# Two norms of the second block: sum inside the key job, memory output with the tokens on the partitions

## Chip, cores and metric

The kernel runs on one core of one Trainium2 chip. The metric is the device time of one execution in microseconds (us). Times of instructions are counted from the start of the profiled execution's span. TensorE is the matmul engine (PE in rows; PEld is its weight load), VectorE is DVE, ScalarE is ACT, GpSimd is POOL. A bank is one of eight accumulation banks of 128 partitions x 512 f32 columns.

## What is computed

The reference is a transformer block pair on 256 tokens and 1024 features, in float32, each with two layers. Only the second pair is touched. Its layer reads, cut to the part around the change:

```python
merged = gates[:, :, 0] * br_a + gates[:, :, 1] * br_b + gates[:, :, 2] * br_c
x = x + rmsnorm(merged @ w_out[l], norm_mix_post[l])          # "p1"
h = rmsnorm(x, norm_mem_pre[l])                               # "n2"
mem_n = rmsnorm(mem, norm_memkv[l])
x = x + rmsnorm(memory_cross_attention(h, mem_n, w_mq[l], w_mkv[l], w_mo[l]),
                norm_mem_post[l])                             # "p2"
h = rmsnorm(x, norm_ffn_pre[l])                               # "n3"
u = h @ w_up[l]
```

`rmsnorm(x, g)` is `x * rsqrt(mean(x*x) + eps) * g` with the mean over the 1024 features of a token. The cross attention has 4 heads of 128 features over 256 memory rows, and its output `o` (256 x 512) is multiplied by `w_mo` (512 x 1024).

## The kernel before, in words

**Layout.** Activations lie with the features on the partitions: X, Y and SQ are 8 tiles of 128 features x 256 tokens. A sum over features is therefore a sum over tiles (on VectorE and GpSimd) and then over partitions (a matmul of the squares with ones).

**Precision.** A product is three matmuls: high part of the weights with the high and with the low part of the data, and low part of the weights with the high part of the data.

**Weights.** All weights come as one stream of chunks of 128 x 1536 f32 in the order of use. SyncE loads a chunk into one of 5 raw buffers; ScalarE rounds it into one of 4 high buffers (`split_hi`, line 639), VectorE subtracts the low part (`split_lo`, line 650), which frees the raw buffer; TensorE frees the split buffers when it has used the chunk (`free_split`). `THREE_AHEAD` (line 832) names jobs at which the splits run three chunks ahead, otherwise it is two.

**Order.** One list `order_b` (line 1797 on), written out by hand, is walked by every engine's program. An entry ("job", name) is a matrix product on TensorE with its evacuation on ScalarE or VectorE. The part that matters, for each of the two layers, is: out0 to out3 (mixing output), mk0a (keys of the first memory head), norm and spread of p1, mk0b, the fronts of n2, mq0, mq1, mk1, the scores and softmax weights of the heads, mv (memory values), mem_turn 2 and 3 (transposes of the softmax weights), mem_values 0 to 3, mo0 to mo3 (memory output, 2 x 128 features each), norm and spread of p2, the fronts of n3, ua0 and ub0.

**A norm of an output, p1, p2 or p3.** ScalarE squares the bank (`scalar_y`, line 2207) and copies it times the gain into Y. GpSimd adds three pairs of squares (`pool_norm`), VectorE the rest (`vector_adds`). TensorE's `tensor_norm` (line 897) runs fillers, waits for `sq_sum` and multiplies with ones (line 904); ScalarE takes the root, VectorE the reciprocal; TensorE's `tensor_spread` (line 909) runs fillers, waits for the factor and spreads it over the partitions (line 916). VectorE multiplies Y by it and adds it to X (`vector_post`, lines 2433 and 2435). Then ScalarE makes x_hi (line 929), VectorE x_lo (line 961), and `first_products` (line 726) of mq0 or ua0 uses them row by row: first the products with x_hi for the job and one tile of the next job, then those with x_lo.

**Fillers.** `keep_busy` (line 719) issues matmuls on zeros (line 722) whose result nobody reads; `WAITS` (line 724) says how many stand ahead of each wait.

**Banks.** `Plan` gives the jobs the bank used longest ago, from three banks or, for names in its last argument, from six; `start_use` waits until the former user's data is out. The four values of mem_values go to four banks, each copied into `mem_o_hi` and `mem_o_lo` by `scalar_memo` and `vector_memo`.

**Mean of the next norm.** n3's squares are made from X by ScalarE (line 955), added by GpSimd and VectorE, and TensorE takes the mean (`tensor_mean`, line 969) behind ub0.

Of the kernel before, what the change touches and what calls it, by code (L numbers as in the profile page):

```python
# [8 lines left out]
F32 = mybir.dt.float32  # L9
# [6 lines left out]
P = 128  # L16
DM = 1024
# [208 lines left out]
def second_jobs(stream):  # L226
# [42 lines left out]
    for i in range(4):  # L269
        job(f"mo{i}", "w_mo_2", "memo", cols(i * T, 2), even(MEM_H))  # L270
# [132 lines left out]
def transformer(nc, known, stream_a, jobs_a, stream_b, jobs_b, const_at,  # L403
                x_in, mem_in, pos_in, w_a, w_b, gains_a, gains_b, consts, out):
    ctx = ExitStack()
    with ctx:
# [175 lines left out]
        memo_bank = [out_bank, score_bank[0], score_bank[1], turn_bank[0]]  # L582
# [13 lines left out]
        class Plan:  # L596
# [3 lines left out]
            def __init__(self, number, s, stream, jobs, uses, operands, wide_ring):  # L600
# [11 lines left out]
                self.of_pool = set()  # L612
                self.hi_ahead, self.lo_ahead, self.pool_ahead = 0, 0, 0
# [28 lines left out]
        def split_lo(pl, dve, l, upto):  # L642

            s = pl.s
            while pl.lo_next < min(upto + 1, pl.stream.chunks):
                c = pl.lo_next
                n = pl.stream.used[c]
                if c not in pl.of_pool:
                    dve.wait_ge(*s.at(l, "weights_hi", c))
                    nc.vector.tensor_tensor(wlo[c % SPLIT][:, 0:n], raw[c % RAW][:, 0:n],  # L650
                                            whi[c % SPLIT][:, 0:n].bitcast(F32), ALU.subtract).then_inc(*s.mark("raw_free", c))
                pl.lo_next += 1

# [70 lines left out]
        WAITS = {"p1_sum": 3, "p1_factor": 3, "p2_sum": 7, "p2_factor": 3, "ua0": 7, "p3_sum": 7, "p3_factor": 3, "q0": 7}  # L724
# [50 lines left out]
        def products(pl, pe, l, name):  # L775
# [10 lines left out]
            for t, tile in enumerate(job.tiles):  # L786
                if name in GROUPS.values() and t == 0:
                    continue
                for k, (slot, c, o, rows, width) in enumerate(tile):
# [24 lines left out]
                    else:  # L814
                        for m in range(QT):
# [7 lines left out]
                            first = False  # L823
                    if o + width == pl.stream.used[c]:
# [7 lines left out]
        THREE_AHEAD = ("mb3", "out1", "out2", "mo0", "mo1", "mo2", "mo3")  # L832
# [24 lines left out]
        def square_mark(tag, pair):  # L857

            branch = {"p1": "out", "p2": "mo", "p3": "down"}.get(tag)
# [953 lines left out]
        for i in range(4):  # L1813
# [6 lines left out]
                    ("job", "mk0a"), ("mem_keys", "mk0a"), ("adds", "p1"), ("chunks", (ahead + 1, ahead + 1)), ("norm", "p1"),  # L1820
# [5 lines left out]
                    ("mem_turn", 2), ("mem_turn", 3)] + [("mem_values", h) for h in range(MEM_H)]  # L1826
        order_b += [("root_table", "mo")] + [("job", f"mo{i}") for i in range(4)] + [("norm", "p2"), ("spread", "p2")]
# [21 lines left out]
        def free_b(name):  # L1849
# [16 lines left out]
            if name.startswith("out") or name.startswith("mo") or name.startswith("down"):  # L1866
                return ("y_scaled", name)
# [9 lines left out]
        for kind, name in order_b:  # L1877
# [6 lines left out]
            elif kind == "job" and name not in WIDE:  # L1884
# [6 lines left out]
            "merged": (XH, XL, lambda k: ("merged_lo", k // 2)), "memo": (OMH, OML, lambda k: ("memo_lo", k)),  # L1891
            "h": (HH2, HL2, lambda k: ("hidden_lo", k))}, ("ua", "ub", "ma", "mb", "mc", "mq"))
# [255 lines left out]
        def tensor_mem_values(pe, l, h):  # L2148
# [6 lines left out]
            if h in (1, 2):  # L2155
                pe.wait_ge(*s.at(l, "map_exp", h + 1))
            for kt in range(QT):
                ins = nc.tensor.matmul(memo_bank[h][:, 0:T], MVB[:, kt, h * MEM_D:(h + 1) * MEM_D], PTM[h % 2][:, kt, :],
# [3 lines left out]
        def tensor_b(pe, l):  # L2162
# [4 lines left out]
            for kind, name in order_b:  # L2167
                if kind == "norm":
# [7 lines left out]
                elif kind == "job" and name in first_of_b:  # L2176
                    first_products(pl, pe, l, name, first_of_b[name])
                elif kind == "job":
# [21 lines left out]
                elif kind == "mem_values":  # L2200
                    tensor_mem_values(pe, l, name)
                    if name == MEM_H - 1:
                        for c, h in enumerate((1, 2, 0)):
                            ring_free[BANKS + c] = s.at(l, "memo_lo", h)
            free_split(pl, pe.drain())

        def scalar_y(pl, act, l, name):
# [5 lines left out]
            g = {"o": "norm_mix_post_2", "m": "norm_mem_post_2", "d": "norm_ffn_post_2"}[name[0]]  # L2213
# [7 lines left out]
        def scalar_memo(act, l, h):  # L2221
            s = B
            act.wait_ge(*s.at(l, "map_heads", h))
# [580 lines left out]
```

## Time and profile before

| what | us |
|---|---|
| median of 3 runs (1664.87 to 1665.67) | 1665.5 |
| profiled execution, its time | 1666.97 |
| profiled execution, its span | 1665.2 |
| TensorE busy | 1623.3 (97%) |
| TensorE's weight load busy | 1574.5 (95%) |
| VectorE busy | 1208.7 (73%) |
| ScalarE busy | 899.1 (54%) |
| GpSimd busy | 120.1 (7%) |

The busy time of TensorE includes the fillers, and a matmul's end is modelled, so that neighbours overlap: the distance between starts is the real pitch. The second block's two layers begin near 700 and 1180 us. A chain of waits is the work that ended last, followed back from the end.

### The profile page before, as it was taken

The page shows a single profiled execution, that of the slowest core. Times are in us where ns is not written, and L with a number is a line of the kernel's source. Part 1 is how long each engine was busy: PE and PEld are TensorE (multiplying, and loading weights), DVE is VectorE, ACT ScalarE, POOL GpSimd, SP SyncE. Part 2 cuts the span into 40 slices and gives each one's busy share as a digit, 9 for nine tenths or more (in the row PEclk, how much of TensorE's full clock was granted, in tenths as well). Part 3 has the DMA queues.
Part 4 walks back from the last instruction along what each step waited for, and adds up shares of the span by engine and source line. Part 5 has one row for each costly group of instructions (what it writes and reads, how often), then busy time and mean ns, then how long its engine had stood idle before and what let it go on. Part 6 is the DMA issues. An engine that isn't in the chain of part 4 may idle for free.

```text
span 1665.2 us, 31856 instructions
## 1 busy us (share of the span) xinstructions
PE 1623.3 (97%) x13566; PEld 1574.5 (95%) x13566; DVE 1208.7 (73%) x1785; ACT 899.1 (54%) x1378; POOL 120.1 (7%) x72
## 2 busy tenths in 40 slices
PE   9988999999999999999999999999899999999997
PEld 9977999999879999999999999999899999999997
DVE  5887777647976777387768868983677768779963
ACT  5576544444775444554545765544435546755552
POOL 2010000020110000210000220001100001020000
PEclk9999999999999999999999999999999999999999
DMA  8222555543215655555345435655364346345550
GB/s 292 98 77 97 200 198 189 193 180 142 96 54 194 209 191 192 200 197 198 129 153 176 164 122 184 215 179 171 111 233 171 134 156 209 133 140 203 186 209 30
DMA packets 53598, 275.03 MB, mean 165 GB/s; under 512 B 6480, under 2 KB 7376, under 8 KB 53328
## 3 DMA queue, kind: packets, MB, share of 16 engines
q1 hardware_dynamic: 53312, 271.94, 46.9%
q8 instruction: 107, 1.75, 0.4%
q10 hardware_dynamic: 144, 1.05, 0.2%
q14 instruction: 35, 0.29, 0.1%
HBM read 271.13 MB, written 1.05 MB: 163 GB/s over the span
## 4 chain that ended last, share of the span: by engine, by line
PE 81%; DVE 12%; ACT 4%; issue 2%; DMA 0%; SPq 0%; ACTq 0%; DVEq 0%
PE bank L810 17%; PE bank L813 17%; PE bank L812 17%; PE scores L810 3%; PE scores L813 3%; PE scores L812 3%; DVE weights_lo L650 3%; PE heads L810 2%; PE heads L813 2%; PE heads L812 2%; ACT probs L1232 1%; PE heads L1974 1%; DVE x_lo L961 1%; PE scores L819 1%; PE scores L822 1%
## 5 line engine op out<-in xcount | busy, mean ns | idle before, releaser
L650 DVE TENSOR_TENSOR weights_lo<-raw,weights_hi 128x1536 fp32r<-128x1536 f32 (+2 forms) x344 | 586.2, 1721 | 224.5 <-ACT weights_hi L639 223.8
L639 ACT ACTIVATE weights_hi<-raw 128x1536 fp32r<-128x1536 f32 (+5 forms) x352 | 500.4, 1441 | 167.0 <-PE bank L813 74.1
L810 PE MATMUL bank<-x_hi,weights_lo 128*128 128x256 f32 (+1 forms) x1524 | 424.6, 279 | 0.3 <-DVE weights_lo L650 0.3
L812 PE MATMUL bank<-x_lo,weights_hi 128*128 128x256 f32 (+1 forms) x1524 | 422.0, 277 | 0.0
L813 PE MATMUL bank<-x_hi,weights_hi 128*128 128x256 f32 (+1 forms) x1524 | 422.0, 277 | 0.0
L810 PEld LDWEIGHTS bank<-x_hi,weights_lo 128*128 128x128 f32 (+1 forms) x1524 | 284.9, 187 | 3.5 <-issue 2.7
L813 PEld LDWEIGHTS bank<-x_hi,weights_hi 128*128 128x128 f32 (+1 forms) x1524 | 284.7, 187 | 0.0
L812 PEld LDWEIGHTS bank<-x_lo,weights_hi 128*128 128x128 f32 (+1 forms) x1524 | 284.6, 187 | 0.0
L810 PE MATMUL bank<-hidden_hi,weights_lo 128*128 128x256 f32 x692 | 191.5, 277 | 2.1 <-DVE hidden_lo L2287 2.1
L812 PE MATMUL bank<-hidden_lo,weights_hi 128*128 128x256 f32 x692 | 191.0, 276 | 0.0
L813 PE MATMUL bank<-hidden_hi,weights_hi 128*128 128x256 f32 x692 | 191.0, 276 | 0.0
L810 PEld LDWEIGHTS bank<-hidden_hi,weights_lo 128*128 128x128 f32 x692 | 129.9, 188 | 2.6 <-DVE hidden_lo L2287 2.4
L812 PEld LDWEIGHTS bank<-hidden_lo,weights_hi 128*128 128x128 f32 x692 | 129.9, 188 | 0.0
L813 PEld LDWEIGHTS bank<-hidden_hi,weights_hi 128*128 128x128 f32 x692 | 129.9, 188 | 0.0
L810 PE MATMUL scores<-x_hi,weights_lo 128*128 128x256 f32 x448 | 123.9, 277 | 0.0
L812 PE MATMUL scores<-x_lo,weights_hi 128*128 128x256 f32 x448 | 123.8, 276 | 0.0
L813 PE MATMUL scores<-x_hi,weights_hi 128*128 128x256 f32 x448 | 123.8, 276 | 0.0
L871 POOL TENSOR_TENSOR squares<-squares 128x512 f32<-128x512 f32 x28 | 50.1, 1788 | 961.1 <-ACT squares L2214 790.9
L810 PEld LDWEIGHTS scores<-x_hi,weights_lo 128*128 128x128 f32 x448 | 84.2, 188 | 0.0
L813 PEld LDWEIGHTS scores<-x_hi,weights_hi 128*128 128x128 f32 x448 | 84.1, 188 | 0.0
L812 PEld LDWEIGHTS scores<-x_lo,weights_hi 128*128 128x128 f32 x448 | 84.1, 188 | 0.0
L1232 ACT ACTIVATE probs<-scores,row,head_factor 128x256 f32<-128x256 f32 x80 | 44.1, 564 | 38.0 <-DVE row L1198 34.3
(433 smaller groups left out, 3481.7 us busy)
## 6 DMA issues: line engine op xcount, KB each, us to landing
raw<-in_w_b SPq DMA_DIRECT2D x202, 768.0 KB, 4.2
raw<-in_w_a SPq DMA_DIRECT2D x120, 768.0 KB, 4.2
raw<-in_w_a SPq DMA_DIRECT2D x16, 512.0 KB, 3.5
raw<-in_w_a SPq DMA_DIRECT2D x2, 736.0 KB, 8.4
raw<-in_w_a SPq DMA_DIRECT2D x2, 672.0 KB, 7.1
x<-in_x SPq DMA_DIRECT2D x2, 512.0 KB, 5.4
mem<-in_mem ACTq DMA_DIRECT2D x1, 1024.0 KB, 8.7
raw<-in_w_b SPq DMA_DIRECT2D x2, 512.0 KB, 4.7
```

The lines of the kernel that those rows point to most:

```text
L639: nc.scalar.activation(whi[c % SPLIT][:, 0:n], raw[c % RAW][:, 0:n], ACT.Copy).then_inc(*s.mark("weights_hi", c))
L650: nc.vector.tensor_tensor(wlo[c % SPLIT][:, 0:n], raw[c % RAW][:, 0:n], whi[c % SPLIT][:, 0:n].bitcast(F32), ALU.subtract).then_inc(*s.mar ...
L810: ins = nc.tensor.matmul(dst, wl, xh, start=start, stop=False, skip_group_check=skip)
L812: nc.tensor.matmul(dst, wh, xl, start=False, stop=False, skip_group_check=skip)
L813: ins = nc.tensor.matmul(dst, wh, xh, start=False, stop=stop, skip_group_check=skip)
L819: ins = nc.tensor.matmul(dst, xl, wh, start=first, stop=False, skip_group_check=True)
L822: ins = nc.tensor.matmul(dst, xh, wh, start=False, stop=last_k, skip_group_check=True)
L871: nc.gpsimd.tensor_tensor(sq[:, 0:2, :], sq[:, 0:2, :], sq[:, 2 * n:2 * n + 2, :], ALU.add).then_inc(*s.mark("sq_pairs", (tag, n)))
L961: nc.vector.scalar_tensor_tensor(out=XL[:, k, :], in0=X[:, k, :], scalar=gains(k), in1=XH[:, k, :].bitcast(F32), op0=ALU.mult, op1=ALU.sub ...
L1232: ins = nc.scalar.activation(PA[c][:, m, :], score_bank[c][:, m * T:(m + 1) * T], ACT.Exp, scale=f[:, m:m + 1], bias=ROW[:, r + m:r + m + ...
L1974: ins = nc.tensor.matmul(out_bank[rows, m * P:(m + 1) * P], VB[:, kt, f * DHD:(f + 1) * DHD], PTB[:, g * kts + kt, :], start=(n == 0), sto ...
```

## The change

The edits are these. (1) p1: `tensor_norm` is called by `products` inside mk0a, behind step k = 5 of 8, and no longer between the jobs; its fillers and those of the spread are 0; on ScalarE the split of chunk `ahead + 1` stands ahead of out3's squares; VectorE subtracts that chunk in two halves, one ahead of the adds and one behind; the copy of mk0a's result stands behind the root. (2) memory values: heads 0 and 1 share a bank, as do 2 and 3, with one copy for each pair; values 0 and 1 stand ahead of the transposes 2 and 3, values 2 and 3 behind mo0. (3) memory output: the weights of `mo` are laid out by head with 512 features a block, the data is the stationary operand, and the result has the tokens on the partitions, in four banks (2 token halves x 2 feature halves). The last job takes heads 2 and 3 bank by bank. (4) p2: squares are summed along the row in the activation itself, the factor is a value per partition and goes into the copies out of the banks, 16 transposes bring the result back, and one VectorE operation per tile multiplies by the gain and adds to X. The p2 fillers and those of ua0 are gone, as is p2 on GpSimd. (5) mk1 may use any of six banks. The split of chunk `last_chunk("mo3") + 3` stands behind ScalarE's copies, its low part behind the fronts of n3.

```diff
@@ second_jobs
-    for i in range(4):
-        job(f"mo{i}", "w_mo_2", "memo", cols(i * T, 2), even(MEM_H))
+    for i in range(MEM_H):
+        job(f"mo{i}", "w_mo_2", "memo", [[(0, PAIR)], [(PAIR, PAIR)]], [(i * MEM_D, MEM_D)], feature=False, slot=i)
@@ banks
-        memo_bank = [out_bank, score_bank[0], score_bank[1], turn_bank[0]]
+        memo_bank = [out_bank, score_bank[0]]
+        token_bank = {(0, 0): bank[0], (0, 1): bank[1], (1, 0): bank[2], (1, 1): score_bank[1]}
+        turned_back = [out_bank, score_bank[0], turn_bank[0], turn_bank[1]]
@@ split_lo
+                    a = n // 2 if c == pl.halved else 0
...
+        def split_lo_half(pl, dve, l, c):
+            dve.wait_ge(*pl.s.at(l, "weights_hi", c))
+            n = pl.stream.used[c] // 2
+            nc.vector.tensor_tensor(wlo[c % SPLIT][:, 0:n], raw[c % RAW][:, 0:n], whi[c % SPLIT][:, 0:n].bitcast(F32), ALU.subtract)
+            pl.halved = c
@@ fillers, products, splits
-        WAITS = {"p1_sum": 3, "p1_factor": 3, "p2_sum": 7, "p2_factor": 3, "ua0": 7, "p3_sum": 7, "p3_factor": 3, "q0": 7}
+        WAITS = {"p1_sum": 0, "p1_factor": 0,  "p3_sum": 7, "p3_factor": 3, "q0": 7}
...
+                    if (name, k) == ("mk0a", 5):
+                        tensor_norm(pl, pe, l, "p1")
...
-        THREE_AHEAD = ("mb3", "out1", "out2", "mo0", "mo1", "mo2", "mo3")
+        THREE_AHEAD = ("mb3", "out1", "out2", "mo0", "mo1")
@@ order_b
-                    ("job", "mk0a"), ("mem_keys", "mk0a"), ("adds", "p1"), ("chunks", (ahead + 1, ahead + 1)), ("norm", "p1"),
+                    ("job", "mk0a"), ("half", ahead + 1), ("adds", "p1"), ("chunks", (ahead + 1, ahead + 1)), ("norm", "p1"), ("mem_keys", "mk0a"),
...
-                    ("mem_turn", 2), ("mem_turn", 3)] + [("mem_values", h) for h in range(MEM_H)]
-        order_b += [("root_table", "mo")] + [("job", f"mo{i}") for i in range(4)] + [("norm", "p2"), ("spread", "p2")]
+                    ("mem_values", 0), ("mem_values", 1), ("mem_turn", 2), ("mem_turn", 3), ("job", "mo0"), ("mem_values", 2), ("mem_values", 3),
+                    ("root_table", "mo"), ("job", "mo1"), ("job", "mo2"), ("turned_norm", "p2")]
@@ the memory output on TensorE
+        def tensor_mo(pl, pe, l, name):
...
+            heads = (2, 3) if name == "mo2" else (int(name[2]),)
+            pe.wait_ge(*s.at(l, "memo_lo", heads[0] // 2))
+            if name == "mo2":
+                steps = [(h, m, n) for m in range(QT) for n in range(2) for h in heads]
+            else:
+                steps = [(heads[0], m, n) for n in range(2) for m in range(QT)]
...
+                ins = nc.tensor.matmul(dst[:, :], xl, wh, start=h == 0, stop=False, skip_group_check=True)
+                free_split(pl, ins)
+                nc.tensor.matmul(dst[:, :], xh, wl, start=False, stop=False, skip_group_check=True)
+                ins = nc.tensor.matmul(dst[:, :], xh, wh, start=False, stop=h == 3, skip_group_check=True)
+        def tensor_turned_norm(pl, pe, l, tag):
...
+                    ins = nc.tensor.transpose(turned_back[k // 2][:, k % 2 * T + m * P:k % 2 * T + (m + 1) * P], Y[:, 4 * m + k // 2, k % 2 * P:(k % 2 + 1) * P], ident)
...
+            ring_free[BANKS + 1] = s.at(l, "y_scaled", ("mo", 3))
+            ring_free[BANKS + 2] = s.at(l, "x_new", (tag, 1))
+            ring_free[BANKS] = s.at(l, "x_new", (tag, 3))
@@ the norm on ScalarE
+        def scalar_turned_norm(pl, act, l, tag):
...
+                    nc.scalar.activation(SQ[:, 2 * i:2 * i + 2, :], two(token_bank[m, n][:, :]), ACT.Square, accum_out=ROW[:, 16 + i:17 + i])\
...
+                nc.scalar.activation(ROW[:, 22 + m:23 + m], ROW[:, 20 + m:21 + m], ACT.Sqrt, scale=1.0 / DM, bias=eps_col).then_inc(*s.mark("norm_root", (tag, m)))
+            act.wait_ge(*s.at(l, "norm_factor", (tag, 1)))
+            for j in (2, 3):
+                nc.scalar.activation(Y[:, 4 + j, :], token_bank[1, 1][:, (j - 2) * T:(j - 1) * T], ACT.Copy, scale=ROW[:, 25:26])\
+                  .then_inc(*s.mark("y_scaled", ("mo", j)))
+            split_hi(pl, act, l, pl.last_chunk("mo3") + 3)
@@ the norm on VectorE
+        def vector_turned_norm(pl, dve, l, tag):
...
+                nc.vector.tensor_tensor(ROW[:, 20 + m:21 + m], ROW[:, 16 + 2 * m:17 + 2 * m], ROW[:, 17 + 2 * m:18 + 2 * m], ALU.add)\
...
+                nc.vector.reciprocal(ROW[:, 24 + m:25 + m], ROW[:, 22 + m:23 + m]).then_inc(*s.mark("norm_factor", (tag, m)))
...
+                for j in range(4 - 2 * m):
+                    nc.vector.tensor_scalar(Y[:, 4 * m + j, :], token_bank[m, j // 2][:, j % 2 * T:(j % 2 + 1) * T], ROW[:, 24 + m:25 + m], None, ALU.mult)\
+                      .then_inc(*s.mark("norm_n", ("scaled", m, j)))
...
+                nc.vector.scalar_tensor_tensor(out=X[:, k, :], in0=turned_back[k // 2][:, k % 2 * T:(k % 2 + 1) * T], scalar=gain_b("norm_mem_post_2", k),
+                                               in1=X[:, k, :], op0=ALU.mult, op1=ALU.add).then_inc(*s.mark("x_new", (tag, k)))
@@ scalar_y
-            if name == "out3":
-                split_hi(pl, act, l, pl.last_chunk(name) + 3)
```

## Rows read from the trace of the kernel before

**Rows 1.** The waits of TensorE between 905 and 1010 us: total, times, longest.

```profile
PE turned L969 <- DVE squares L895: 0.6, 1, 0.6
```

**Rows 2.** Timeline of TensorE, 928 to 932 us: start us, us, what.

```profile
928.46 0.83 PE L722 MATMUL bank<-quiet 128*128 128x128 f32 x6
929.12 0.50 PE L904 MATMUL bank<-const,squares 128*128 128x2 f32 x4
929.49 0.91 PE L722 MATMUL bank<-quiet 128*128 128x128 f32 x6
930.24 0.67 PE L916 MATMUL bank<-const,norm_factor 128*128 128x128 f32 x4
930.66 0.37 PE L810 MATMUL bank<-mem_hi,weights_lo 128*128 128x256 f32 x1
```

**Rows 3.** Timeline of TensorE, 981 to 990 us.

```profile
981.77 1.72 PE L722 MATMUL bank<-quiet 128*128 128x128 f32 x14
...
987.54 0.36 PE L751 MATMUL heads<-x_hi,weights_lo 128*128 128x256 f32 x1
...
989.56 0.38 PE L751 MATMUL heads<-x_hi,weights_lo 128*128 128x256 f32 x1 [0.36 <-ACT x_hi L929]
```

**Rows 4.** The chain of waits, 924 to 1004 us: start us, us, what.

```profile
981.97 0.61 ACT squares L2214
...
985.97 0.43 DVE y L2433
...
996.06 2.32 DVE weights_lo L650
...
999.96 0.61 PE turned L969 x4
```

**Rows 5.** Timeline of ScalarE, 925 to 930 us.

```profile
925.83 0.60 ACT L2214 ACTIVATE squares<-bank 128x512 f32<-128x512 f32 x1 [2.95 <-PE bank L813]
926.32 1.48 ACT L639 ACTIVATE weights_hi<-raw 128x1536 fp32r<-128x1536 f32 x1
...
929.66 0.26 ACT L854 ACTIVATE norm_root<-bank,row 128x4 f32<-128x4 f32 x1 [0.63 <-PE bank L904]
```

**Rows 6.** Timeline of VectorE, 926 to 931 us.

```profile
926.46 0.42 DVE L892 TENSOR_TENSOR squares<-squares 128x256 f32<-128x256 f32 x1 [1.59 <-ACT squares L2214]
...
927.83 1.76 DVE L650 TENSOR_TENSOR weights_lo<-raw,weights_hi 128x1536 fp32r<-128x1536 f32 x1 [0.49 <-ACT weights_hi L639]
...
930.94 0.42 DVE L2433 TENSOR_TENSOR y<-y,bank 128x256 f32<-128x256 f32 x1 [0.80 <-PE bank L916]
```

**Rows 7.** Timeline of TensorE, 965 to 971 us.

```profile
965.73 0.39 PE L822 MATMUL bank<-weights_hi,mem_hi 128*128 128x512 f32 x1
965.96 1.03 PE L2138 MATMUL turned<-const,probs_m 128*128 128x128 f32 x8
...
970.55 0.42 PE L810 MATMUL bank<-mem_o_hi,weights_lo 128*128 128x256 f32 x1
```

**Rows 8.** Timeline of VectorE at the end of mv.

```profile
966.16 0.69 DVE L843 COPY mem_v<-bank 128x512 f32<-128x512 f32 x1 [2.08 <-PE bank L822]
```

**Rows 9.** Groups by line and shape: busy us, mean ns of one, idle before.

```profile
L1005 DVE TENSOR_SCALAR dif_v<-bank,token_factor 128x256 f32<-128x256 f32 x8 | 3.5, 478 | 0.0
...
L2218 ACT ACTIVATE y<-bank,gains_b 128x256 f32<-128x256 f32 x48 | 20.0, 475 | 0.0
L2117 ACT ACTIVATION_READ_ACCUMULATOR probs_m<-scores,row,token_factor 128x1 f32 x16 | 3.2, 200 | 0.0
```

**Rows 10.** Timeline of VectorE, the split of x before ua0.

```profile
991.53 3.26 DVE L961 SCALAR_TENSOR_TENSOR x_lo<-x,gains_b,x_hi 128x256 fp32r<-128x256 f32 x8
```

**Rows 11.** Stretches: us, busy PE, PEld, DVE, ACT, POOL, granted clock, DMA share, GB/s.

```profile
42.00:48.00 6.00, 6.00 (x39) 6.00 (x40) 4.31 (x9) 1.58 (x2) 0.00 (x0) 0.72 0.26 74
981.00:988.00 7.00, 6.40 (x55) 6.05 (x54) 3.81 (x9) 2.42 (x6) 2.18 (x2) 1.00 0.46 162
...
1176.00:1184.00 8.00, 4.08 (x22) 4.08 (x23) 7.86 (x15) 6.06 (x13) 1.28 (x1) 0.57 0.00 0
```

More of the change, by code:

```diff
@@ L1883, in transformer @@
                 uses_b += [("mv", ("values_first", "mv")), ("mv_rest", ("values", "mv"))]
-            elif kind == "job" and name not in WIDE:
+            elif kind == "job" and name not in WIDE and not name.startswith("mo"):
                 uses_b.append((name, free_b(name)))
@@ L2167, in tensor_b @@
             for kind, name in order_b:
-                if kind == "norm":
+                if kind == "norm" and name != "p1":
                     tensor_norm(pl, pe, l, name)
@@ L2177, in tensor_b @@
                     first_products(pl, pe, l, name, first_of_b[name])
+                elif kind == "job" and name.startswith("mo"):
+                    tensor_mo(pl, pe, l, name)
                 elif kind == "job":
@@ L2201, in tensor_b @@
                     tensor_mem_values(pe, l, name)
-                    if name == MEM_H - 1:
-                        for c, h in enumerate((1, 2, 0)):
-                            ring_free[BANKS + c] = s.at(l, "memo_lo", h)
+                elif kind == "turned_norm":
+                    tensor_turned_norm(pl, pe, l, name)
             free_split(pl, pe.drain())
+        def tensor_mo(pl, pe, l, name):
+            s = pl.s
+            if name == "mo0":
+                for n in range(BANKS):
+                    pe.wait_ge(*ring_free[n])
+                pe.wait_ge(*s.at(l, "map_exp", 3))
+            heads = (2, 3) if name == "mo2" else (int(name[2]),)
[4 more added lines that the diff above has]
+                steps = [(heads[0], m, n) for n in range(2) for m in range(QT)]
+            place = {(h, n): pl.jobs[f"mo{h}"].tiles[n][0][1:] for h in heads for n in range(2)}
+            later = [place[h, n][0] for h, m, n in steps]
+            here = set()
+            for at, (h, m, n) in enumerate(steps):
+                c, o, rows, width = place[h, n]
+                if c not in here:
+                    pe.wait_ge(*s.at(l, *pl.raw_mark(c)))
+                    here.add(c)
+                dst, wh, wl = token_bank[m, n], whi[c % SPLIT][:, o:o + width], wlo[c % SPLIT][:, o:o + width]
+                xh, xl = OMH[:, h, m * P:(m + 1) * P], OML[:, h, m * P:(m + 1) * P]
+                ins = nc.tensor.matmul(dst[:, :], xl, wh, start=h == 0, stop=False, skip_group_check=True)
+                free_split(pl, ins)
+                nc.tensor.matmul(dst[:, :], xh, wl, start=False, stop=False, skip_group_check=True)
+                ins = nc.tensor.matmul(dst[:, :], xh, wh, start=False, stop=h == 3, skip_group_check=True)
+                if h == 3:
+                    ins.then_inc(*s.mark("filled", ("mo", m, n)))
+                if c not in later[at + 1:] and (h, n) == max(key for key, spot in place.items() if spot[0] == c):
+                    if o + width == pl.stream.used[c]:
+                        pl.unfreed = c
+            pl.chunk_at = c
@@ L2469, in vector_b @@
                     split_lo(pl, dve, l, name[0])
+                elif kind == "half":
+                    split_lo_half(pl, dve, l, name)
                 elif kind == "ffn_in":
```

86 lines of the change are left out of this document (62 added, 24 removed).

## The prediction

> **What bounds the kernel now.** I read first who TensorE waits for, around the first layer's two places that the change touches, then the timelines there, then the chain. Between 905 and 1010 us TensorE waits only three times, 0.6 us at most; one of them is at the mean before the feed-forward block [rows 1]. So the time is TensorE's queue, and it shrinks only where TensorE waits, or where it runs matmuls that do nothing: the fillers of line 722, which hide waits in the busy time. There are two such places in each of the two layers, and the rows of the second layer (near 1409 and 1463 us) repeat those of the first within 0.1 us.
>
> Place one, the norm p1 of the mixing output: from the first filler at 928.46 to mk0b at 930.66 are 2.20 us, in which the sum takes 0.37 (929.12 to 929.49) and the spread 0.42 (930.24 to 930.66) [rows 2]. Place two, the norm p2 of the memory output: mo's matmuls end at 981.77, the first product of ua0 starts at 987.54 and two rows later stalls until 989.56 [rows 3]. The chain of waits runs there through ScalarE and VectorE, not TensorE: square 981.97, scaling 985.97, a weight remainder behind the next norm's squares 996.06, and only at 999.96 TensorE again [rows 4].
>
> **Part 1: sum inside mk0a.** Removed: both sets of fillers. Moved: the sum to behind the sixth of eight steps of mk0a, the split of a weight chunk on ScalarE to before out3's squares, its remainder on VectorE in two halves around the adds, and the key copy behind the root. mk0a takes 24 matmuls of 0.117 (half the pitch of 512 columns below), so it starts near 928.46 - 2.8 = 925.65 and TensorE comes to the sum at 927.75. Is the sum ready? ScalarE can split the chunk once out3 has passed three quarters, some 924.4 to 925.9, so the square of out3 keeps its start of 925.83 [rows 5]. VectorE then does half a remainder, half of 1.76, say 0.9 [rows 6], from 925.92; the adds, which started at 926.46, start at 926.85 and end at 927.7, just in time. After the sum starts, the root starts 0.54 later (929.12 to 929.66 before) [rows 2, 5], so 928.29, ends 928.55, the reciprocal ends 928.8; the second half remainder ends 928.5 before it. mk0a with the sum in it ends at 928.87. The spread starts then and mk0b at 929.3 instead of 930.66: **1.35 us gained**. Bounds: 1.41 if nothing is waited for (2.20 less 0.79), and 0.5 if the half remainder delays the sum by its whole 0.9. I take 1.35, since each hand-over has its row. The first scaling followed the spread's start by 0.70 (930.24 to 930.94) [rows 2, 6] and does so again; mq0 waits for nothing before and has the same distances after. ScalarE's next chunk, whose buffer is now freed only by mk0b's first matmul, lies beside mk0b.
>
> **Part 2: memory values and mo.** The 96 matmuls of 256 columns become 48 of 512. The pitch of 512 columns is 0.23 (965.73 to 965.96) [rows 7] against 0.115 for 256, so mo's work stays 11 us: nothing. Fewer and wider copies to mem_o on ScalarE and VectorE cost less work, but mo0 now waits for a 512-column pair. What was no wait before becomes two. (a) Values 0 stand directly behind mv and need its copies, of which VectorE's runs from 966.16 to 966.85 [rows 8]; before, the transposes of the last two heads (1.03) covered it exactly [rows 7]. Idle 0.95. (b) Values 0 and 1 then run 1.9 (half of some 3.7 between the transposes' end near 967.0 and mo0 at 970.55) to 968.85; copy 0.60 and remainder 0.69 of 512 columns with hand-overs end at 970.3, while the transposes cover until 969.8. Idle 0.5. Values 2 and 3 lie between mo0 and mo1 and cover the second pair. So mo ends **1.5 us later**, at 983.3 by the old clock. Bounds: 1.0 to 2.0.
>
> **Part 3: factor in the copies, transposes back.** I count from the end of the last mo matmul (981.94 before, 0.03 ahead of the square). mo2 fills the four banks at -4.1, -2.7, -1.4 and 0 (six matmuls of 0.23 each). For tokens 0 to 127 squares, sum, root and factor are done at -1.3; VectorE's four scaled copies of 256 columns cost 0.48 each, 0.44 apart [rows 9], until +0.5. Last square 0.03 to 0.72, with 0.2 of it for reading the accumulator [rows 9]; add, root, reciprocal until 1.44; two scaled copies on VectorE until 2.4 and two on ScalarE (0.475 each [rows 9]) until 2.37. TensorE's 16 transposes (8 took 1.03 [rows 7], so 2.0 in all) lie in its wait, the last eight behind those copies; the first pair is readable at 2.5. VectorE's eight fused updates of X, each like the scaling of 0.43 at 985.97 [rows 4] and 0.4 apart like x_lo (eight in 3.26) [rows 10], end at 2.9, 3.3, ... 5.7. ScalarE has put a chunk's split of 1.48 behind its copies, until 3.7 [rows 5]; x_hi(0) is there at 4.15. ua0 takes ub0's bank too, which is free when the fourth update is done, 4.1 and a hand-over. So ua0 starts at 4.2, and at 0.69 us a row it never catches ScalarE at 0.42 (48 such copies in 20.0 us [rows 9]). Before it started at 5.6 and lost 0.6 in the stall: 6.2. **2.05 gained**; with part 2 the net is 0.55. Bounds for the whole tail: 1.0 (every hand-over of the ten in it 0.1 dearer) to 2.5.
>
> **Part 4: the wait at the mean.** VectorE ended x_lo and waited for the chunk's split, so that its remainder began at 996.06 [rows 4], 14.1 on this clock. Now ScalarE's squares start when x_hi is done, at 7.0, and VectorE ends x_lo (3.26) at 9.0. It then has one weight remainder more than before (it was done during mo), so two of up to 2.3 beside GpSimd, and three adds: 14.5 to 14.9. TensorE comes to the mean at 15.35. Before, it came at 17.4 and waited until 18.0. **0.6 gained**, 0 to 0.6. Behind it TensorE is the bound, the weight loads have room (their share of the DMA engines was 0.46 between 981 and 988 [rows 11]), and GpSimd has lost p2's adds altogether.
>
> **Sum.** 1.35 - 1.5 + 2.05 + 0.6 = 2.5 us per layer, 5.0 for two. The profiled execution had a span of 1665.2 and a time of 1666.97, 1.5 above the median of 1665.5; the sum is a difference, so it goes onto the median: **1660.5 us**.
>
> **The clock.** The fillers also kept TensorE's activity up. Between 981 and 988, with them, the granted clock stayed at 1.00 (2.4 GHz); between 1176 and 1184, behind an idle time of 5 us, it averaged 0.57; and between 42 and 48, where the records show TensorE busy throughout but the matmuls before had only two columns, 0.72 [rows 11]. At the half level (1.2 GHz) that is 0.28 x 6 = 1.7 us lost in one fall, 0.43 x 8 = 3.4 in the longer. The new tail has 4.2 us with about 2 us of transposes in it and no filler, between these cases. The Trainium skill (TensorE: Matmul & The Clock Gate, "Part 1: The HAM clock gate") says that the clock falls to half after an idle stretch and that what comes next starts cold; taken strictly it would have each of the two tails followed by a fall, 1660.5 + 3.4 = 1663.9. The trace agrees for the 5 us of idling and does not decide for this mixture.
>
> **The rivals.**
> 1. The clock falls behind one tail (1662.2) or both (1663.9). For it: the removed fillers. Against it: the transposes, in the middle of the wait. Chance 0.25.
> 2. Place two gives nothing: the ten hand-overs of part 3 and the waits (a) and (b) are at their dear ends, and only p1 counts: 1665.5 - 2.7 = 1662.8. It may lose another 0.5 per layer, 1663.8. Chance 0.13.
> 3. The gain is real but another engine takes it back, VectorE with its extra remainder at the mean or in the feed-forward block, where it is busiest: 1665.0. Against it: VectorE is 3 us earlier there. Chance 0.07.
> 4. Slower: the long fall of 1176 to 1184, behind each tail. Price 3.4 a layer, 6.8 in all: 1660.5 + 6.8 = 1667.3; with rival 2 on top 1669.6. It decides from 2.5 us lost per layer on. Against it: 16 transposes lie where there were 5 us of nothing. Chance 0.05.
>
> My forecast, all four parts as worked out within their bounds (1659.0 to 1662.0), has 0.50.
>
> **How the numbers follow.** About 0.2% (3.3 us, below 1662.2) is what a measurement of this kernel can tell from no change. Faster by more: the forecast's 0.50 and nearly half of rival 1, 0.10: 0.60. Within: the rest of rival 1, rivals 2 and 3, and part of 4: 0.36. Slower by more: 0.04. The range that leaves out 2 in 10 reaches from 1658.8, the good ends, to 1664.4, past rivals 1 and 2.
>
> **What would show it.** mk0b starts 0.8 to 0.9 us behind the end of mk0a, without a filler. values 0 start near 1.0 us after mv, mo0 after a second wait. ua0 starts some 4.2 us after mo2 and runs without a stall, and TensorE's wait on VectorE's squares is gone. Wrong would be: a wait at the sum inside mk0a, ua0 later than 5 us, the updates of X further than 0.45 apart, or a granted clock below 1 behind a tail.

## The result and the profile after

| kernel | median us | runs | ratio to before, 95% interval |
|---|---|---|---|
| before | 1665.6 | 4 (1664.9 to 1665.8) | |
| after | 1655.2 | 4 (1654.1 to 1658.8) | 0.9943 [0.9929, 0.9956] |

The change is 10.3 us faster where 5.0 were forecast, and the time lies below the range. The profiled execution of after has a span of 1653.8 us and a time of 1655.5.

I first measured how far apart the same landmarks lie in both traces. Each value is a difference of two starts: "keys" runs from the first matmul of mk0a to the first of mk1, "output" from the last matmul of mv to the last of the memory output, "behind it" from there to the last matmul of down3, "turn" from there to VectorE's first work on the scores of the next layer. The first row runs from the start of the span to the same work in the second block's first layer.

| stretch, us | before | after | forecast | measured |
|---|---|---|---|---|
| first block and start of the second | 793.30 | 791.45 | 0 | -1.85 |
| keys, layer 0 / 1 | 20.99 / 21.13 | 19.90 / 19.96 | -1.35 | -1.09 / -1.17 |
| output, layer 0 / 1 | 15.93 / 15.92 | 17.53 / 17.45 | +1.5 | +1.60 / +1.53 |
| behind it, layer 0 / 1 | 189.49 / 189.30 | 186.85 / 186.90 | -2.65 | -2.64 / -2.40 |
| turn from layer 0 to 1 | 103.83 | 98.89 | 0 | -4.94 |

In this pair of traces the four parts of the change did what the forecast says of them, within 0.3 us each: 4.2 us of gain for both layers. Over the traces of the experiments below it is less. "Behind it" took 188.87 to 189.49 us in before, e1, e3 and e7, where its code is the same (mean 189.12), and 186.81 to 187.36 in after, e2, e4 and e8 (mean 186.97); that is 2.15 a layer, and with 1.05 for "keys" and -1.53 for "output" the parts gain some 1.7 a layer, 3.3 in all. As much again in this pair, 4.9 us, is won once, in a stretch that the diff doesn't touch, and 1.85 in the first block. The rest of the 11.4 us between the two spans, 0.5, is in the stretches between.

What happens at the turn is the first row of TensorE's waits over the whole of the kernel before, which the forecast doesn't use:

```profile
PE bank L722 <- DVE y L2433: 5.0, 1, 5.0
PE bank L819 <- DVE dif_v L1005: 3.1, 2, 1.6
```

One wait of 5.0 us, at a filler. The timeline of TensorE in the kernel before shows its place, between the factor of p3 and the next layer's first query projection q0:

```profile
1174.25 0.66 PE L916 MATMUL bank<-const,norm_factor 128*128 128x128 f32 x4
1179.92 3.34 PE L722 MATMUL bank<-quiet 128*128 128x128 f32 x14 [5.01 <-DVE y L2433]
1182.93 0.45 PE L751 MATMUL bank<-x_hi,weights_lo 128*128 128x256 f32 x1
```

The same place after:

```profile
1170.27 0.67 PE L929 MATMUL bank<-const,norm_factor 128*128 128x128 f32 x4
1171.05 1.82 PE L733 MATMUL bank<-quiet 128*128 128x128 f32 x14
1172.62 0.37 PE L762 MATMUL bank<-x_hi,weights_lo 128*128 128x256 f32 x1
...
1174.57 0.39 PE L762 MATMUL bank<-x_hi,weights_lo 128*128 128x256 f32 x1 [0.32 <-ACT x_hi L942]
```

From the spread of the factor to the first product there are 8.68 us before and 2.35 after. Before, TensorE had the factor spread into a bank and then asked for q0's bank, which was the same one: `start_use` waits until VectorE has used the factor for its last tile (line 2433), and the fillers, which are meant to bridge a wait, stand behind that wait. They then run at half clock, 3.34 us instead of some 1.6. ScalarE's row says that the data had long been there:

```profile
1175.86 0.51 ACT L929 ACTIVATE x_hi<-x,gains_b 128x256 fp32r<-128x256 f32 x1 [1.93 <-DVE x L2435]
```

The bank plan gives narrow uses the three plain banks in turn, oldest first, over the whole layer. The change takes six uses out of that sequence (the memory output's four jobs, p2's sum and factor) and lets mk1 have any of six banks. Worked through the list of uses: before, p3's factor and q0 both get bank 0; after, the factor gets bank 2 and q0 bank 0. The six uses that go away are two full turns of three banks and move nothing: without them, but with mk1 on three banks, both get bank 0 again. So it is mk1's freedom alone that shifts the rotation by the layer's end; e1 and e2 below test this.

The waits of TensorE after, over the whole kernel; the 5.0 is gone, and the last two shown are new:

```profile
PE bank L830 <- DVE dif_v L1018: 3.1, 2, 1.6
...
PE heads L2264 <- DVE y L2305: 2.1, 2, 1.1
...
PE bank L762 <- DVE x L2310: 1.9, 2, 1.0
```

TensorE after at the two places of the change. p1, answering to [rows 2]: no filler, the sum inside mk0a, the spread, mk0b.

```profile
925.54 0.28 PE L821 MATMUL bank<-mem_hi,weights_lo 128*128 128x256 f32 x1
926.04 0.58 PE L917 MATMUL bank<-const,squares 128*128 128x2 f32 x4
926.48 0.36 PE L821 MATMUL bank<-mem_hi,weights_lo 128*128 128x256 f32 x1
...
927.28 0.68 PE L929 MATMUL bank<-const,norm_factor 128*128 128x128 f32 x4
927.91 0.38 PE L821 MATMUL bank<-mem_hi,weights_lo 128*128 128x256 f32 x1
```

The values and the output, answering to [rows 7] and [rows 3]: the two waits in front of the output, and two more in the tail.

```profile
962.79 0.40 PE L833 MATMUL bank<-weights_hi,mem_hi 128*128 128x512 f32 x1
964.08 1.97 PE L2171 MATMUL heads<-probs_tm,mem_v 128*128 128x256 f32 x8 [0.89 <-DVE mem_v L856]
965.88 1.04 PE L2151 MATMUL turned<-const,probs_m 128*128 128x128 f32 x8
967.75 0.47 PE L2244 MATMUL bank<-weights_hi,mem_o_lo 128*128 128x512 f32 x1 [0.83 <-DVE mem_o_lo L2333]
...
980.32 0.39 PE L2247 MATMUL scores<-weights_hi,mem_o_hi 128*128 128x512 f32 x1
...
982.73 0.44 PE L2264 MATMUL heads<-const,y 128*128 128x128 f32 x2 [1.07 <-DVE y L2305]
...
984.97 0.36 PE L762 MATMUL bank<-x_hi,weights_lo 128*128 128x256 f32 x1 [0.97 <-DVE x L2310]
```

And the granted clock in both tails, answering to [rows 11] (columns as there):

```profile
980.00:984.00 4.00, 2.93 (x20) 2.00 (x18) 3.09 (x9) 2.86 (x7) 0.00 (x0) 1.00 0.28 118
984.00:988.00 4.00, 3.03 (x26) 3.06 (x27) 4.00 (x12) 4.00 (x10) 0.00 (x0) 1.00 0.02 4
...
1454.00:1458.00 4.00, 2.68 (x19) 1.79 (x17) 3.10 (x10) 3.04 (x6) 0.00 (x0) 1.00 0.21 86
1458.00:1462.00 4.00, 3.28 (x28) 3.31 (x29) 4.00 (x11) 4.00 (x11) 0.00 (x0) 1.00 0.01 2
```

TensorE is idle for a quarter of these 8 us and works at the full 2.4 GHz all the same. The 1.85 us of the first block are of another kind: before, the clock averaged 0.72 from 42 to 48 us [rows 11] and 1.00 from 145 to 151; after it is the other way round, although the code there is the same. The traces have two or three falls of the clock in that stretch, near 43, 146 and 386 us, whatever the kernel, and it took between 790.96 and 795.62 us over all traces of this study. So a difference of 1 to 2 us between two single times says little here, and the stretches of the traces say more.

### The profile page after: what moved, and what is told of

Same layout as the page of the kernel before. It is cut to its first block, busy times and chain, and to the rows that moved or that the text cites. A ratio compares the mean times of both kernels' runs of the same rounds, so it can differ in the third digit from the quotient of the medians.

```text
span 1653.8 us, 31520 instructions
## 1 busy us (share of the span) xinstructions
PE 1612.7 (98%) x13394; PEld 1559.0 (94%) x13394; DVE 1207.2 (73%) x1793; ACT 895.5 (54%) x1372; POOL 116.7 (7%) x66
## 3 DMA queue, kind: packets, MB, share of 16 engines
q10 hardware_dynamic: 144, 1.05, 0.2%
HBM read 271.13 MB, written 1.05 MB: 165 GB/s over the span
## 4 chain that ended last, share of the span: by engine, by line
PE 83%; DVE 11%; ACT 3%; issue 2%; POOL 0%; ACTq 0%; DVEq 0%; POOLq 0%
PE bank L821 16%; PE bank L824 16%; PE bank L823 16%; PE scores L821 4%; PE scores L824 3%; PE scores L823 3%; DVE weights_lo L654 2%; PE heads L821 2%; PE heads L824 2%; PE heads L823 2%; ACT probs L1245 1%; PE heads L1987 1%; DVE x_lo L974 1%; PE bank L733 1%; PE bank L762 1%
## 5 line engine op out<-in xcount | busy, mean ns | idle before, releaser
L821 PE MATMUL bank<-x_hi,weights_lo 128*128 128x256 f32 (+1 forms) x1498 | 417.2, 279 | 0.0
L823 PE MATMUL bank<-x_lo,weights_hi 128*128 128x256 f32 (+1 forms) x1498 | 414.7, 277 | 0.0
L824 PE MATMUL bank<-x_hi,weights_hi 128*128 128x256 f32 (+1 forms) x1498 | 414.6, 277 | 0.0
L821 PEld LDWEIGHTS bank<-x_hi,weights_lo 128*128 128x128 f32 (+1 forms) x1498 | 279.9, 187 | 3.1 <-issue 2.7
L823 PEld LDWEIGHTS bank<-x_lo,weights_hi 128*128 128x128 f32 (+1 forms) x1498 | 279.8, 187 | 0.0
L824 PEld LDWEIGHTS bank<-x_hi,weights_hi 128*128 128x128 f32 (+1 forms) x1498 | 279.8, 187 | 0.0
L821 PE MATMUL heads<-x_hi,weights_lo 128*128 128x256 f32 x250 | 69.3, 277 | 0.4 <-DVE weights_lo L654 0.4
```

The costliest lines, as they stand in the source:

```text
L821: ins = nc.tensor.matmul(dst, wl, xh, start=start, stop=False, skip_group_check=skip)
L823: nc.tensor.matmul(dst, wh, xl, start=False, stop=False, skip_group_check=skip)
L824: ins = nc.tensor.matmul(dst, wh, xh, start=False, stop=stop, skip_group_check=skip)
```

## The experiments

The kernel before was run beside each group on the same chip: 1666.0 us for e1 to e4, 1666.4 for e5 to e8, 1666.5 for e9 and e10. Theory A is the bank rotation.

### One word put into the kernel before, one taken out of after

e1 is before with mk1 allowed in six banks, and e2 is after without that:

```diff
-            ... ("ua", "ub", "ma", "mb", "mc", "mq"))
+            ... ("ua", "ub", "ma", "mb", "mc", "mq", "mk1"))
```

> The kernel before with one word added: mk1 may use any of six banks. Theory A (the surplus of the gain is a bank: before, q0 of the second layer is given the bank that p3's factor still holds, so TensorE waits 5.0 us for VectorE's last scaling and its clock falls; one narrow use fewer turns the ring, and p3's factor then lies on another bank): 1665.6 - 5.0 = 1660.6 us, the wait of 5.0 us at q0 is gone. Rival B (the surplus comes from the two changed norms, which are worth twice what I worked out, or from the clock by chance): 1665.6 us, within 0.7.

> The changed kernel with mk1 back on three banks, which gives p3's factor and q0 the same bank again. Theory A: 1655.2 + 5.0 = 1660.2 us, the wait of 5 us at q0 of the second layer is back. Rival B: 1655.2 us.

| run | median us | ratio | turn, us |
|---|---|---|---|
| e1 | 1659.8 | 0.9958 [0.9946, 0.9970] | 98.91 |
| e2 | 1663.3 | 0.9981 [0.9972, 0.9991] | 104.30 |

The waits of TensorE in e1, whole kernel, from the first row:

```profile
PE bank L819 <- DVE dif_v L1005: 3.1, 2, 1.6
```

and in e2:

```profile
PE bank L733 <- DVE y L2540: 5.0, 1, 5.0
```

One word removes the 5.0 us wait from the old kernel, and its removal brings the wait back into the new one, with everything else in place. This settles theory A. How much the turn is worth varies. With the wait in it, it took 103.83 us in before, 104.30 in e2 and 105.57 in e3 (below); in every trace without the wait it took 98.9 to 99.0. In e3 the clock fell later, and more products ran in the slow time. So the wait costs 4.9 to 6.7 us, and the 4.9 of the first table is the low end. The times agree: by the medians e1 is 6.2 us faster than before (7.0 by the ratio), and after, run again as e4, is 6.1 faster than e2. Part of e1's gain may be the first block, 2.3 us shorter in its one trace. e2 keeps the four parts: the stretches of its two layers add up to 4.0 us of gain, and its turn is 0.5 longer than before's, so its trace leaves 3.5 where the times say 2.7 (3.2 by the ratio).

### Part 1 alone

e3 is before with only the change of p1 (sum in mk0a, halved remainder, no fillers, splits moved), and the banks as before. e4 is after once more.

> The kernel before with part 1 alone (sum inside mk0a, no fillers, two half remainders). The order of bank uses stays. Theory A: the traces show mk1 2.94 us earlier where the start of mk0a is 1.86 earlier, so 1.1 us per layer, 2.3 in all: 1663.3 us. Rival B (the norms are worth double): 1661 us or less.

> The changed kernel unchanged, as the control on the same chip: 1655.2 us by both theories. Early in the span (before 700 us, where nothing is changed) its profile shows by where the granted clock falls how much of a difference is chance: up to 1.9 us in the two traces so far.

e3 took 1664.8 us, ratio 0.9990 [0.9980, 0.9999], with 19.94 and 19.95 us for "keys" instead of 20.99 and 21.13. Part 1 is worth 1.05 and 1.18 us a layer by itself, what it is worth in after. The time shows less than twice that, 1.2 us by the medians and 1.7 by the ratio. e4: 1657.2 us, ratio 0.9943 [0.9930, 0.9956], the same as the first time.

### What the halved remainder bought

e8 is after with the remainder left whole:

```diff
-                    ("job", "mk0a"), ("half", ahead + 1), ("adds", "p1"), ...
+                    ("job", "mk0a"), ("chunks", (ahead + 1, ahead + 1)), ("adds", "p1"), ...
```

> The kernel after with VectorE's remainder of the next key chunk left whole and ahead of the two additions of the first norm, as it stood before the change. Theory 1 (the place of the sum among VectorE's work is what the halving bought): the sum over the partitions waits 0.8 to 1.0 us longer, and the stretch from the first matmul of the first key job to the first of the second goes from 19.9 to 20.7 us in each layer; the time is 1.2 to 1.8 us above after's. Theory 2 (the place of the sum inside the job is what counts, and the other work of the job covers the wait): the stretch stays at 19.9 to 20.1 us.

```profile
PE bank L917 <- DVE squares L908: 0.9, 1, 0.9
```

The sum inside mk0a waits 0.9 us (TensorE's waits in e8, 920 to 932 us), and "keys" takes 20.75 us in each layer instead of 19.90 and 19.96. The one run took 1659.0. Without the halving, the place inside the job keeps only 0.3 us of 1.1.

### The wait and the fillers behind it

e7 is before without q0's fillers, so that the 5.0 us wait stands alone:

```diff
-        WAITS = {..., "p3_factor": 3, "q0": 7}
+        WAITS = {..., "p3_factor": 3, "q0": 0}
```

> The kernel before, with the seven matmul fillers ahead of the first query projection left out; the bank that the projection asks for still waits 5.0 us for the last block's norm. Before, the fillers ran after that wait, at half clock, 3.34 us. Theory A (the wait for the bank delays the layer's turn, and the fillers behind it cost their 3.3 us, part of which the clock takes back): the wait stays at about 5.0 us, the stretch from the last lower projection to the next layer's first scores goes from 103.8 to 101.5 to 103 us, so the time falls by 1 to 2.3 us and not by the 4.9 of the change. Theory B (the fillers keep the clock, the wait costs nothing of its own): without them the clock stays low for longer and the stretch grows beyond 104 us.

```profile
1178.05 0.58 PE L751 MATMUL bank<-x_hi,weights_lo 128*128 128x256 f32 x1 [5.01 <-DVE y L2433]
1178.43 0.41 PE L754 MATMUL bank<-x_hi,weights_hi 128*128 128x256 f32 x1
```

The turn is 102.48 us: 1.35 less than before, 3.6 more than after. The products now run in the slow time themselves, 0.21 us apart instead of 0.115. The timed ratio is 0.9992 [0.9983, 1.0001], 1.3 us, which its interval does not quite part from nothing. The turns with the wait and with fillers differ by as much among themselves (103.83 to 105.57), so one trace gives no firm price for the fillers: 1.4 us beside before, up to 3.1 beside e3. The wait for the bank and the slow clock behind it stay without them. The start of the first product, counted from the last of down3, differs by 6.3 us between before (11.79) and after (5.45); the change wins 4.9, since with the earlier start two stalls appear, at x_hi and at x_lo:

```profile
PE bank L774 <- DVE x_lo L974: 0.6, 1, 0.6
PE bank L762 <- ACT x_hi L942: 0.3, 1, 0.3
```

(TensorE's waits after, 1168 to 1272 us). The other 0.5 was not followed up.

### The new waits in front of the output

e5 puts work in front of both:

```diff
-                    ("mem_values", 0), ("mem_values", 1), ("mem_turn", 2), ("mem_turn", 3), ("job", "mo0"), ("mem_values", 2), ("mem_values", 3),
+                    ("mem_turn", 2), ("mem_turn", 3), ("mem_values", 0), ("mem_values", 1), ("mem_values", 2), ("mem_values", 3), ("job", "mo0"),
```

> The kernel after with TensorE's order between the memory keys and the memory output changed: both turns first, then the four groups of values, then the output's matmuls. In the trace of after, TensorE waits 0.9 us at the turned weights (for mem_v) and 0.8 us at the first output matmul (for mem_o_lo). Theory 1 (both waits are only a matter of order, and work of TensorE can stand in front of them): the stretch from the last key matmul to the last output matmul goes from 17.5 to 15.9 us in each layer, nothing comes back behind it, and the span falls by 3.3 us: about 1653.9 us beside the 1657.2 that after took on this chip. Theory 2 (the chain through VectorE's lower halves sets the end, and the wait moves to the mean of the next norm): the stretch falls as much, and the stretch behind it grows from 186.9 by 1 to 1.6 us; the time stays at 1656.5 to 1657.2 us.

e6 adds two edits in the tail: the chunk's split leaves the place between ScalarE's copies and x_hi, and the first pair of transposes goes to the bank that ub0 asks for.

```diff
-        turned_back = [out_bank, score_bank[0], turn_bank[0], turn_bank[1]]
+        turned_back = [score_bank[0], out_bank, turn_bank[0], turn_bank[1]]
...
-            split_hi(pl, act, l, pl.last_chunk("mo3") + 3)
```

> The kernel of the order experiment with two more edits in the tail of the second block: the upper half of the new stream is split by ScalarE ahead of the squares' half and not in between, and the banks of the transposes back are given out so that the first one freed is the one the next upper projection asks for. Theory 1 (the start of the upper projection after the tail is what the layer waits for): it starts up to 0.8 us sooner after the last output matmul, 3.4 to 3.9 us instead of 4.4, and the time falls by up to 1.6 us below the order experiment. Theory 2 (the sum of the third norm, which comes through VectorE and GpSimd, is the limit): the gain is lost in a wait at that sum or at its factor, and the time is that of the order experiment within 0.6 us.

| run | median us | ratio | output, layer 0 / 1 | behind it, layer 0 / 1 |
|---|---|---|---|---|
| e5 | 1656.0 | 0.9943 [0.9930, 0.9955] | 16.34 / 16.25 | 187.02 / 188.43 |
| e6 | 1653.6 | 0.9932 [0.9919, 0.9944] | 16.25 / 16.25 | 186.82 / 188.06 |

The output's stretch fell by 1.2 us in each layer and not by the 1.6 I expected, because mo0 still waits:

```profile
PE bank L2244 <- DVE mem_o_lo L2333: 0.4, 1, 0.4
```

(e5, 960 to 975 us). In layer 0 nothing of it came back behind (187.02 and 186.82 beside 186.85). In layer 1, 1.2 to 1.5 us did, and neither of my two theories has the reason. It is the clock. Stretches of e5 from the second layer's tail:

```profile
1453.66:1457.66 4.00, 1.95 (x15) 1.23 (x13) 3.09 (x10) 3.54 (x8) 0.00 (x0) 0.94 0.01 2
1456.00:1458.00 2.00, 1.03 (x8) 0.82 (x7) 2.00 (x6) 2.00 (x4) 0.00 (x0) 0.79 0.02 4
1458.00:1460.00 2.00, 2.00 (x11) 2.00 (x11) 2.00 (x6) 2.00 (x6) 0.00 (x0) 0.50 0.00 0
1460.00:1462.00 2.00, 2.00 (x17) 2.00 (x17) 2.00 (x6) 2.00 (x5) 0.58 (x1) 0.85 0.00 0
```

TensorE is busy for 1.95 of 4 us, and then 11 matmuls instead of 20 fit into two microseconds, at 1.2 GHz. e6 has the same, 0.50 from 1458 to 1460; the first layer's tail, with the same instructions, stays at 1.00 in both. The order of e5 is not the reason either. After has the same stretch in its tail, as have e2, e4 and e8, and none of their eight tails lost the clock. After:

```profile
1454.72:1458.72 4.00, 1.96 (x14) 1.23 (x13) 3.10 (x10) 3.54 (x8) 0.00 (x0) 1.00 0.03 13
```

The two edits that e6 adds gave 0.2 us behind the output in its undisturbed layer (186.82 beside e5's 187.02), and nothing when e6 was run again (187.00 and 187.01 in e10): no gain of theirs is shown.

### Fillers against the fall of the clock

e9 is e6 with seven small matmuls ahead of the second half of the transposes back and three ahead of the upper projection; e10 is e6 again.

```diff
             for m in range(QT):
+                for n in range(7 if m else 0):
+                    nc.tensor.matmul(turn_bank[1][:, T + P:T + 2 * P], QUIET[:, 0:1].to_broadcast([P, P]), QUIET[:, 0:1].to_broadcast([P, P]), start=True, stop=True, skip_group_check=True)
...
-        WAITS = {"p1_sum": 0, "p1_factor": 0,  "p3_sum": 7, "p3_factor": 3, "q0": 7}
+        WAITS = {"p1_sum": 0, "p1_factor": 0, "ua0": 3, "p3_sum": 7, "p3_factor": 3, "q0": 7}
```

> The kernel of the order, split and banks experiment (e6) with seven small bf16 matmuls of TensorE ahead of the second half of the transposes back, where it waits 1.1 us for the scaled tokens, and three ahead of the upper projection. In e6's trace the granted clock fell to half behind the second layer's tail, from about 1456.6 to 1460.2 us, which the first layer's did not, and the stretch behind it is 188.06 instead of 186.82 us. Theory 1 (the two waits of 1.1 and 0.4 us in the tail let the clock go, and it is TensorE's own idle time that does it): the fillers lie in the waits and cost nothing, the clock stays at 1.00 in both tails, both stretches are 186.8 to 187.0, and the time is 1.0 to 1.3 us below e6's. Theory 2 (where the clock falls is chance of where the stage lies, and fillers of this size do not hold it): the clock falls behind one of the tails as often as in e6, and the time is e6's within 0.5 us, or up to 0.6 more where the fillers delay the projection.

> The kernel e6 once more, beside e9, to see what repeats. Theory 1 (the fall of the clock behind the second tail belongs to this order of work): it is there again, with 188.0 to 188.5 us behind the second layer's output instead of 186.8. Theory 2 (chance): the clock stays at 1.00 in both tails or falls in the other one, and the time differs from e6's 1653.6 by up to 1.5 us for that alone.

| run | median us | ratio | behind it, layer 0 / 1 | clock in the tails |
|---|---|---|---|---|
| e9 | 1656.1 | 0.9937 [0.9924, 0.9950] | 187.11 / 187.32 | 1.00 / 1.00 |
| e10 | 1654.8 | 0.9931 [0.9918, 0.9944] | 187.00 / 187.01 | 1.00 / 1.00 |

Layer 1's tail in e9, 1457 to 1461 us (TensorE busy throughout), and the same place of the tail in e10:

```profile
1457.00:1461.00 4.00, 4.00 (x37) 3.91 (x35) 2.82 (x9) 2.38 (x7) 0.00 (x0) 1.00 0.00 0
```

```profile
1454.00:1456.00 2.00, 0.93 (x8) 0.71 (x8) 1.46 (x6) 1.13 (x3) 0.00 (x0) 1.00 0.00 0
```

e10 answers its question: the same program kept the clock this time, so the fall is chance, in two of the six tails of e5, e6 and e10 and in two of fourteen with those of after, e2, e4 and e8. With the fillers it did not come in two tails, which are too few to show that they prevent it. They are not free: 0.1 us in layer 0 and 0.3 in layer 1. At 1.2 to 1.5 us for a fall that comes two times in fourteen, what they could save is an estimated 0.2 a tail, no more than they cost, and e9's times are not better. I leave them out.

The fastest version by its times is thus e6: 1653.6 and 1654.8 us, ratios 0.9932 and 0.9931, against 0.9943 for after both times. The intervals of the two kernels overlap; the 1.2 us a layer that TensorE saves in front of the output stands in every trace with this order (e5, e6, e9 and e10).

## Why the prediction was wrong

**The step that failed** is the one in "What bounds the kernel now" that lets the time shrink at "two such places in each of the two layers" only. The sum therefore has four terms, for p1 and the memory output, and none for edit (5), mk1 in six banks: that edit stood at nothing without a reason. The runs put 4.9 to 6.7 us in its place: the 5.0 us wait for a bank at the turn between the layers, and the slow clock behind it, are gone with that edit alone (e1) and back without it (e2). The bank plan should have been followed to the layer's end. The forecast and all four rivals have their times at 1660.5 or above, because none looked past the mean of n3. Two readings would have caught it. The argument rests on the waits of TensorE between 905 and 1010 us [rows 1]; the whole kernel's first row is the 5.0 us at line 722. And the stretch 1176 to 1184 was on my table, quoted as "an idle time of 5 us" to price a slow clock [rows 11], without the question what ended it, and whether the change moves that.

**Part 1** was forecast at 1.35 and gave 1.09 and 1.17, 1.05 and 1.18 alone (e3). mk0b, at which the forecast counted the gain, starts 0.89 and 0.74 us sooner behind mk0a's start; some 0.2 to 0.4 more came by mk1's start and was not followed up. The sum starts 2.27 us behind mk0a's start (2.10 forecast), without a wait in TensorE's rows. It costs 0.44 instead of 0.37, and the spread 0.63 (927.28 to 927.91) instead of 0.42. Both now stand between other products and not behind fillers; that this is the reason was not tested. That the halved remainder carries it was right (e8); the bound of 0.5 for the case without it was near the 0.3 measured.

**Part 2** was forecast at -1.5 and gave -1.60 and -1.53. Wait (a) measured 0.89 for 0.95, wait (b) 0.83 for 0.5. Both are matters of order, as e5 shows: 1.2 of the 1.6 us can be had back.

**Part 3** was forecast at 2.05. From the last output matmul to the first product with x_lo, there are 12.11 us before and 10.19 after: 1.92. The upper projection starts 4.65 behind the start of that last matmul, some 4.4 behind its end, where 4.2 was forecast. The updates of X come at 983.21, 984.00 and 984.78 for two each, the 0.4 apart that the forecast took; it caught no stall behind its start, as forecast.

**Part 4**, 0.6: from the last output matmul to the mean are 18.30 us before and 15.85 after, 2.45 in all, so 0.53 beyond part 3. TensorE's wait at the mean is gone. Over all traces parts 3 and 4 together gave 2.15 instead of the 2.65 of the sum, and this pair 2.64 and 2.40: which of the two was oversized is open. The reserve is thin for a reason that I had not seen, see the last section: with e6's faster tail, 0.2 us of waiting is back at this place.

**The rivals.** Rival 1, a clock that falls behind the tails, did not come in after's traces (eight tails of after, its repeat, e2 and e8 at 1.00), yet it did in e5 and e6, at 1.2 to 1.5 us where it was priced at 1.7. The section of the Trainium skill cited with it (TensorE: Matmul & The Clock Gate, "Part 1: The HAM clock gate") has the clock fall after an idle stretch. The forecast read that as a fall behind each tail; the traces do not bear this reading out, with two falls in fourteen tails, whose single waits are 1.1 us at most. Rival 3 is refuted, since nothing was taken back in "behind it". Rival 4 did not come: no run showed a long fall behind a tail. Rival 2 is refuted by the same stretch: with the output's 1.5 to 1.6 taken off, place two nets 1.0 and 0.9 us a layer in this pair, and some 0.6 over all traces, about half of the 1.15 forecast. That the change gained more than forecast in spite of this is luck: the wait that went away was in nobody's sum.

## What to carry to other kernels

Where buffers or banks are handed out in rotation, a change of the uses in one place can move the assignment everywhere behind it; here one use did, and six others, two full turns of the rotation, did not. Before costing an edit, run the plan for both versions and look where a use follows directly on the one whose bank it gets; and begin with the waits over the whole kernel, since the largest wait is a candidate even when it lies 200 us away from the diff. Fillers that stand behind the wait they should bridge do not bridge it, and here they ran at half clock.

## What the runs showed of the hardware

**GpSimd beside a busy VectorE.** The first add of n3's squares (128 x 512) took 2.20 us on GpSimd before and 5.93 after. GpSimd in before, then in after:

```profile
993.75 2.20 POOL L871 TENSOR_TENSOR squares<-squares 128x512 f32<-128x512 f32 x1 [10.50 <-ACT squares L955]
```

```profile
988.78 5.93 POOL L884 TENSOR_TENSOR squares<-squares 128x512 f32<-128x512 f32 x1 [50.72 <-ACT squares L968]
```

VectorE in after, over the same time:

```profile
986.35 3.26 DVE L974 SCALAR_TENSOR_TENSOR x_lo<-x,gains_b,x_hi 128x256 fp32r<-128x256 f32 x8
989.51 3.43 DVE L654 TENSOR_TENSOR weights_lo<-raw,weights_hi 128x1536 fp32r<-128x1536 f32 x2
...
995.68 0.43 DVE L908 TENSOR_TENSOR squares<-squares 128x256 f32<-128x256 f32 x1 [0.70 <-POOL squares L886]
```

After, the add lies wholly beside work of VectorE without a gap, whose remainders keep their 1.7 us each; VectorE at last waits 0.70 us for GpSimd. In e10, a kernel with the same work whose chunk is split later, VectorE has a gap of 0.94 us there (GpSimd, then VectorE of e10, 985 to 999 us):

```profile
987.61 2.53 POOL L884 TENSOR_TENSOR squares<-squares 128x512 f32<-128x512 f32 x1 [48.89 <-ACT squares L968]
```

```profile
989.92 4.04 DVE L654 TENSOR_TENSOR weights_lo<-raw,weights_hi 128x1536 fp32r<-128x1536 f32 x2 [0.94 <-ACT weights_hi L642]
```

The add takes 2.53 us, and now it is VectorE whose remainders are longer, 2.0 each. So in one kernel GpSimd was held up and in the other VectorE. That agrees with the Trainium skill (SBUF — State Buffer, "Who interferes with whom"), which has the two engines share a pair of ports under an exclusive lock; no run here was made to take it apart. In after the add took 3.7 us longer, and it had started 3.6 sooner, counted from the last output matmul (8.46 instead of 12.09). So it ended at 14.39 instead of 14.29: the whole head start was gone, and with it most of part 4's reserve.

**A clock that depends on more than the program.** The same instructions kept 1.00 in one tail and fell to 0.50 in another, in the same execution (e5, e6), and not at all in a repeat (e10). In the first block each trace had two or three of the falls near 43, 146 and 386 us, and not always the same. A stretch can be compared between traces only after its clock has been read.
